# A start-up's sums moved between engines, two loads on another queue, and one VectorE step split in two

## The chip, the cores and the metric

The kernel runs as one program on the 8 cores of one Trainium2 chip, without traffic between them. Each core computes 128 of the 1024 output positions and does for it all the work on the positions before them. The metric is the device time of the slowest core in microseconds (us). The engines of a core are TensorE (PE in the rows, its weight loads PEld), VectorE (DVE), ScalarE (ACT), GpSimd (POOL) and SyncE (SP), which in this kernel issues the transfers.

## The reference, cut to what matters

```python
def reference(x, c, ada_w, ada_b, norm_mix_g, ...):
    cond = jax.nn.silu(c)
    mod = cond @ ada_w[l] + ada_b[l]
    sh1, sc1, g1, sh2, sc2, g2 = jnp.split(mod, 6, axis=-1)
    h = modulate(rms_norm(x, norm_mix_g[l]), sh1, sc1)
    proj = h @ w_in0
    ...
    # rwkv7_time_mix, on proj's last columns
    a = jax.nn.sigmoid(a0 + a_lo @ a_up)
    kk = heads(f32(k * k_k))
    kk = kk / jnp.maximum(jnp.linalg.norm(kk, axis=-1, keepdims=True), 1e-12)
    k = k * (1 + (a - 1) * k_a)
    y = rwkv7_scan(rh, heads(decay), kh, vh, -kk, kk * ah)
    ...
    x = x + g1[:, None, :] * mix
    h = modulate(rms_norm(x, norm_ffn_g[l]), sh2, sc2)
    x = x + g2[:, None, :] * conv_ffn(h, ffn_w_up[l], ffn_conv_w[l], ffn_conv_b[l], ffn_w_down[l])
```

x is 1024 positions by 1024 features, in float32. rms_norm divides each position by the root of the mean of its 1024 squares. k_a is a vector over features; "k's product" below is the multiplication of k by (1 + (a - 1) k_a).

## The kernel before

Work lies with features on the 128 partitions and positions along the free axis: X holds 8 feature tiles (`KT`) of 128 x 1024. The order of instructions on each engine is written out by hand, one program per engine, and semaphores tie them together (`need(engine, name, count)` waits until `name` has reached `count`). All transfers stand in one list on SyncE's queue; each engine runs its own list strictly in order.

The start. SyncE loads the vectors `vec`, X in four loads of two tiles, the first three constant matrices of `con` (identity, block ones, ones), and then weights: `wraw` (projection weights, one 128 x 1024 tile per output block n), `adat` and `adas` (rows of ada_w). ScalarE squares each X tile into one of the three places of `sqt` (L344). TensorE multiplies each squared tile by a matrix of ones and adds up in PSUM, in two halves of 512 columns (L1186 is the line of the helper that all matmuls go through); between the second and the third tile it also spreads the conditioning vector (`junk`) over the partitions. In the trace each float32 matmul stands as two records. After the eighth tile ScalarE makes `rstd` (L335, L357). VectorE normalises tile 0 (L685), computes its coefficients (L690, L693), ScalarE writes the rounded high part HI (L363) and the exact product X (L364), VectorE the low part LO (L703), and TensorE begins the projection with HI and LO of tile 0. Weights too are split into a rounded part `whi` (ScalarE, L351) and a low part `wlo`; the low part of block 0 is made by VectorE (L672), those of all later blocks by GpSimd (`split_lo`, L1094). While tile t+1 is being prepared, TensorE does `shift_mm` (matmuls of one column on `adas`) and `pre_block(0, t)`, `pre_block(1, t)`.

The units. After the projections the recurrence is solved in 8 units `it` (4 pairs of heads, 2 halves of 512 positions). In each of them VectorE masks products of TensorE into `Pm` (`joint(level, group)`, L918), copies XR (`xr_evac`, L887), advances the state (`state`, L880), and on the side prepares the next unit: a running sum (`decay_sum`, L749), `k_scaled` (L755, L757, and k's product L759), `kk_unit` (L763, L765). TensorE's `double(level, group)` waits for the mask of its level and group, and for XR. GpSimd turns masked blocks into triangular ones (L1153, L1155, L1158), subtracts the identity from Lm (L1165) and scales k for the next unit (L1121 to L1126), once `km` and `pexp` are there.

After the units come the output projection, the second norm and the convolutional FFN, in which TensorE runs nearly without a break.

Of the kernel before, what the change touches and what calls it, by code (L numbers as in the profile page):

```python
# [16 lines left out]
F32 = mybir.dt.float32  # L17
F32R = mybir.dt.float32r
ALU = mybir.AluOpType
# [35 lines left out]
DOTS = (6, 10, 14, 18, 22, 24, 28, 32, 32)  # L55
RUN = 3
AHEAD = 2
SHIFT_W = TOK + 2
G_TILE, K_TILE, V_TILE, Q_TILE, R_TILE = 0, 1, 2, 3, 7
SQ = 4  # L60
# [38 lines left out]
def build(nc, xF, xown, adaw0, adaw, vecs, consts, wpre, wown, loraw, wout, wffn, out):  # L99
    with ExitStack() as ctx:  # L100
        sems = {}

        def sem(name):
            if name not in sems:
                sems[name] = ctx.enter_context(nc.semaphore(name))
            return sems[name]

        def need(eng, name, count):

            if count > 0:  # L110
                eng.wait_ge(sem(name), count)
# [30 lines left out]
        LO = at("LO", 68, [P, KT, S], F32R)  # L142
        X = at("X", 100, [P, KT, S])
        adat, cond, junk = row(132, 0, 156, ("adat", [P, 4, D]), ("cond", [P, D]), ("junk", [P, D]))
        sqt, rstd, adas = row(156, 0, 192, ("sqt", [P, 3, S]), ("rstd", [P, S]), ("adas", [P, 4, D]))


        pl, *pkv = row(156, 0, 192, ("pl", [P, S]), *[(f"pkv{n}", [P, S]) for n in range(2 * NJ)])
# [107 lines left out]

        @block.sync
        def _(sp):
            sp.dma_start(vec[:, :], vecs).then_inc(sem("vec_in"), 16)
            for t in range(0, KT, 2):  # L260
                sp.dma_start(X[:, t:t + 2, :], xF[t:t + 2].rearrange("t p s -> p t s")).then_inc(sem(f"x_in{t // 2}"), 16)
                if t == 0:
                    sp.dma_start(con[:, 0:3 * P], consts[:, 0:3 * P]).then_inc(sem("sums_in"), 16)

            def load_ada(n):
                need(sp, "ada_used", n - 3)
# [5 lines left out]


            load_pre(0)
            load_pre(1)
            for t in range(KT):
                load_ada(t)
                need(sp, "ada_mm", t - 3)
                sp.dma_start(adas[:, t % 4, :], adaw0[t]).then_inc(sem(f"adas_in{t % 4}"), 16)
            load_pre(2)  # L280
            sp.dma_start(con[:, 3 * P:], consts[:, 3 * P:]).then_inc(sem("con_in"), 16)
            sp.dma_start(lw[0][:, :, :], loraw[0]).then_inc(sem("lw_in0"), 16)
# [44 lines left out]
        def _(act):  # L327
            SIGMOIDS, LOGS = "sigmoid_and_others", "natural_log_exp_and_others"

            logs = [0]  # L330

            def log(dst, src, **kw):
# [7 lines left out]
            act.preload_act_table_set(LOGS)  # L340
            for t in range(KT):
                act.wait_ge(sem(f"x_in{t // 2}"), 16)
                need(act, "ssq_mm", t - 2)
                act.activation(sqt[:, t % 3, :], X[:, t, :], ACT.Square).then_inc(sem("sq"), 1)  # L344
            act.wait_ge(sem("cond"), 3)
            act.activation(cond[:, :], two(0), ACT.Copy).then_inc(sem("cond"), 1)

# [4 lines left out]


            split_hi(0)
            act.wait_ge(sem("ssq_mm"), KT)
            log(rstd[:, :], two(4), bias=vec[:, V_EPS:V_EPS + 1], scale=1.0 / D)
            act.activation(rstd[:, :], rstd[:, :], ACT.Exp, scale=-0.5).then_inc(sem("rstd"), 1)  # L357
            split_hi(1)
# [290 lines left out]
        def _(dve):  # L649
# [18 lines left out]
                last = dve.tensor_scalar(junk[:, k * P:(k + 1) * P], ident, ccol[:, k:k + 1], None, ALU.mult)  # L668
            last.then_inc(sem("cond"), 1)

            dve.wait_ge(sem("whi_made"), 1)
            dve.tensor_tensor(wlo[0][:, :], wraw[0][:, :], whi[0][:, :].bitcast(F32), ALU.subtract).then_inc(sem("wlo_made"), 1)  # L672

            def ada(n):

# [34 lines left out]
            for t in range(KT):  # L710
                if t + 1 < KT:
                    ada(t + 1)
                    unit_x(t + 1)
                low_part(t)
                if t + 1 < KT:
                    coefficients(t + 1)


            def jcol(j, a):
# [31 lines left out]
            def k_scaled(it):  # L751
                j, par = unit(it)
                dve.wait_ge(sem("lora_ev"), it * 2 + 2)
                need(dve, "scaled", it * 3)
                step(dve.tensor_scalar(omka[:, :], jcol(j, J_KA), -1.0, 1.0, ALU.mult, ALU.add))  # L755
                done()
                step(dve.tensor_scalar(h["km"], aa[it], jcol(j, J_KA), omka[:, 0:1], ALU.mult, ALU.add))  # L757
                done()
                dve.tensor_tensor(h["km"], pk[j][:, toks(par)], h["km"], ALU.mult).then_inc(sem("km"), 1)  # L759

# [59 lines left out]


            k_scaled(0)
            squares_low(0)
            own_mix(G_TILE)
            kk_unit(0)
# [79 lines left out]
            for it in range(NU + 1):  # L905
# [76 lines left out]
                    break  # L982
                if nxt:
                    decay_sum(it + 1)
                if it and nxt:
                    k_scaled(it + 1)
                if it == 1:
                    attended(2)
                if it == 0:
                    scores(0)  # L990
                joint(0, 0)
                if it == 0:
                    k_scaled(1)
                joint(0, 1)
                xr_evac(it, 0, 1)
                for lev in range(NLEV):
                    if lev < NLEV - 1:
                        joint(lev + 1, 0)
                    if it == 0 and lev == 1:
                        scores(1)  # L1000
                    chain_s(pi, lev)
                    if lev < NLEV - 1:
                        joint(lev + 1, 1)
                    xr_evac(it, lev + 1, 1)
                    if it == 0 and lev == 3:
                        scores(2)
                    if it == 0 and lev == 1:
                        rk_product(j)
                    if nxt and lev == (1 if it == 0 or par else 0):
                        kk_unit(it + 1)  # L1010
                    if par and lev == 4 and it + 3 < NU:
                        lora_split(j + 2)
                    if it == 0 and lev and lev % 2 == 0:
                        probs_summed(lev // 2 - 1)
                        if lev == 4:
                            probs_summed(2)
                    if lev == 1 and not nxt:
                        ln_centre(0)
                    if it and lev == 0 and par == 0:
                        rk_product(j)  # L1020
                    if lev == (1 if it else 2) and par == 0:
                        keep(j)
                    if lev == 0 and par:
                        for hh in range(2):
                            dve.wait_ge(sem("ar_mm"), j + 1)
                            dve.tensor_tensor(aro[:, hh, :, :], ps[:, 7, 0:QCH * P].rearrange("p (c h t) -> p h c t", h=2, t=CH)[:, hh, :, :], bc(con[:, C_UP * P:C_UP * P + CH], QCH), ALU.mult).then_inc(sem("aro"), 1)
# [64 lines left out]
        def _(pool):  # L1091
# [4 lines left out]
            pool.wait_ge(sem("sums_in"), 16)  # L1096
            pool.tensor_copy(blk_r[:, :], cm(C_BLK))
            pool.tensor_copy(ident_r[:, :], ident).then_inc(sem("pads"), 1)
            pool.wait_ge(sem("wlo_made"), 1)
            for n in range(1, NPRE):  # L1100
                split_lo(n)

            pool.wait_ge(sem("pre_mm"), NPRE - 1)
# [80 lines left out]
        def _(pe):  # L1184
# [3 lines left out]
            pe.wait_ge(sem("sums_in"), 16)  # L1188
            pe.wait_ge(sem("pads"), 1)

            for t in range(KT):
                pe.wait_ge(sem("sq"), t + 1)
                for hf in range(2):
                    last = mm(ps[:, 4 + hf, :], ones, sqt[:, t % 3, hf * HALF:(hf + 1) * HALF], start=(t == 0), stop=(t == KT - 1))
                last.then_inc(sem("ssq_mm"), 1)
                if t == 1:
                    pe.wait_ge(sem("cond"), 2)
                    for k in range(KT):
                        last = mm(ps[:, k // 4, k % 4 * P:(k % 4 + 1) * P], ones, junk[:, k * P:(k + 1) * P], start=(k % 4 == 0))
                    last.then_inc(sem("cond"), 1)  # L1200


            pe.wait_ge(sem("cond"), 1)
# [625 lines left out]
```

## Time and profile before

| what | value |
|---|---|
| median of 3 runs | 597.03 us (596.57 to 597.31) |
| profiled execution, its own time | 597.49 us |
| span of its slowest core (6) | 595.7 us |
| spans of the 8 cores | cores 1 and 2: 586.3 and 587.2 us; the other six: 593.8 to 595.7 us |
| TensorE matmul busy | 558.4 us, 94% |
| VectorE, ScalarE, GpSimd busy | 422.5, 324.8, 219.5 us |
| chain that ended last | TensorE 81%, VectorE 10%, issue 4%, ScalarE 3% |

The span counts from a core's first to its last instruction; the execution's own time is 1.8 us above the span of its slowest core. All rows are of core 6 where no other is named. The granted clock is a share of TensorE's full 2.4 GHz: 0.50 is the level of 1.2 GHz.

### The profile page before, as it was taken

The numbers are of one execution on the slowest core, as the hardware profiler recorded it, in microseconds if no ns is written. First come the engines' busy times: TensorE is split into PE (matmuls) and PEld (weight loads), VectorE is DVE, ScalarE is ACT, GpSimd is POOL, SyncE is SP. The second block draws the span as 40 slices with busy tenths as digits, with TensorE's granted clock in tenths as the row PEclk, the third lists the DMA queues.
The fourth block names the chain that finished last, engine by engine and source line by source line (L and its number), as shares of the span: only waits on it lengthen the run. The fifth ranks groups of instructions, "written<-read, shape, count | busy, mean of one in ns | idle before, by whom it ended". The sixth has DMA issues, their size and how long they took to land.

```text
span 595.7 us, 10485 instructions; the slowest of 8 cores (586.3 to 595.7 us)
## 1 busy us (share of the span) xinstructions
PE 558.4 (94%) x3931; PEld 493.1 (83%) x3931; DVE 422.5 (71%) x838; ACT 324.8 (55%) x606; POOL 219.5 (37%) x165
## 2 busy tenths in 40 slices
PE   2959999999999999999999999999989889999996
PEld 1558888888898879888988989888988789999995
DVE  1176798998435878896889778885651346888886
ACT  4543534221345988689767977674732274444442
POOL 0010043312146475473737464564100035444442
PEclk9965999999999999999999999999999999999999
DMA  8976649975650001000100002000206099999910
GB/s 238 347 250 174 212 143 317 297 234 179 207 178 1 9 3 72 1 1 10 72 1 2 1 1 72 3 1 2 108 1 211 12 317 334 347 347 342 344 81 35
DMA packets 16545, 82.01 MB, mean 138 GB/s; under 512 B 1648, under 2 KB 2416, under 8 KB 13680
## 3 DMA queue, kind: packets, MB, share of 16 engines
q1 hardware_dynamic: 16496, 81.34, 41.3%
q8 instruction: 32, 0.52, 0.4%
q14 instruction: 17, 0.14, 0.1%
HBM read 80.81 MB, written 0.52 MB: 137 GB/s over the span
## 4 chain that ended last, share of the span: by engine, by line
PE 81%; DVE 10%; issue 4%; ACT 3%; DMA 1%; SPq 0%; DVEq 0%; POOL 0%; ACTq 0%
PE ps L1186 78%; DVE sh L880 2%; PE ps L1278 2%; DMA con<-consts 1%; DVE Pm L918 1%; DVE XR L887 1%; DVE sh L871 1%; PE ps L1485 1%; DVE Xf L937 1%; DVE t L765 0%; DVE kk L763 0%; DVE modA L690 0%; DVE Lm L927 0%; DVE km L757 0%; DVE Km L928 0%
## 5 line engine op out<-in xcount | busy, mean ns | idle before, releaser
L1180 POOL TENSOR_TENSOR dlo<-slot,dhi 128x1024 fp32r<-128x1024 f32 x22 | 52.2, 2372 | 113.8 <-ACT dhi L637 113.8
L1186 PEld LDWEIGHTS ps<-h,slot 128*128 128x128 f32 x704 | 82.0, 190 | 3.6 <-issue 1.7
L1186 PE MATMUL ps<-h,slot 128*128 128x130 f32 x704 | 82.5, 275 | 1.5 <-DVE h L1050 1.5
L487 ACT ACTIVATE XR<-ps 128x512 fp32r<-128x512 f32 x144 | 78.5, 594 | 9.5 <-PE ps L1186 8.1
L678 DVE SCALAR_TENSOR_TENSOR junk<-adat,cond 128x1024 f32<-128x1024 f32 x40 | 59.6, 1491 | 6.4 <-DMA adat<-adaw 4.3
L880 DVE SCALAR_TENSOR_TENSOR sh<-sh,pend,ps 64x64 f32<-64x64 f32 x128 | 35.7, 279 | 34.8 <-PE ps L1186 31.9
L1094 POOL TENSOR_TENSOR wlo<-wraw,whi 128x1024 fp32r<-128x1024 f32 x8 | 20.4, 2547 | 97.6 <-ACT whi L351 97.6
L1186 PE MATMUL ps<-XR,Pm 128*128 128x256 f32 (+1 forms) x320 | 54.3, 292 | 0.2 <-DVE XR L887 0.2
L1186 PE MATMUL ps<-HI,whi 128*128 128x512 f32 x144 | 47.0, 408 | 6.5 <-DVE LO L703 6.5
L1078 DVE TENSOR_TENSOR alo<-gu,ahi 128x128 fp32r<-128x128 f32 x22 | 45.6, 2074 | 0.8
L1186 PE MATMUL ps<-LO,whi 128*128 128x512 f32 x144 | 46.2, 403 | 0.0
L1186 PE MATMUL ps<-HI,wlo 128*128 128x512 f32 x144 | 46.1, 402 | 0.0
L1186 PE MATMUL ps<-Pm,XR 128*128 128x128 f32 x256 | 40.9, 282 | 3.9 <-DVE Pm L918 3.9
L1186 PEld LDWEIGHTS ps<-XR,Pm 128*128 128x128 f32 x320 | 43.0, 190 | 0.5 <-issue 0.3
L918 DVE TENSOR_TENSOR Pm<-ps,con 128x256 fp32r<-128x256 f32 x80 | 33.3, 421 | 14.1 <-PE ps L1186 13.1
L1153 POOL TENSOR_TENSOR Tr<-Lm,con 128x512 fp32r<-128x512 f32 x16 | 20.4, 1277 | 59.7 <-DVE Km L928 59.7
L642 ACT ACTIVATE gu<-ps,vec 128x128 f32<-128x128 f32 x44 | 17.7, 453 | 40.6 <-PE ps L1186 40.6
L477 ACT ACTIVATE vu<-ps 64x128 f32<-64x128 f32 x64 | 17.4, 271 | 39.0 <-PE ps L1186 38.0
L1186 PEld LDWEIGHTS ps<-Pm,XR 128*128 128x128 f32 x256 | 33.7, 191 | 5.3 <-DVE Pm L918 4.6
L1186 PEld LDWEIGHTS ps<-HI,whi 128*128 128x128 f32 x144 | 27.5, 196 | 11.7 <-issue 6.5
L887 DVE CAST XR<-ps 128x512 fp32r<-128x512 f32 x48 | 32.8, 683 | 0.7
L1186 PEld LDWEIGHTS ps<-HI,wlo 128*128 128x128 f32 x144 | 28.2, 196 | 6.2
(243 smaller groups left out, 1316.6 us busy)
## 6 DMA issues: line engine op xcount, KB each, us to landing
slot<-wffn SPq DMA_DIRECT2D x22, 1536.0 KB, 24.9
adat<-adaw SPq DMA_DIRECT2D x40, 512.0 KB, 6.2
wring<-wown SPq DMA_DIRECT2D x5, 1024.0 KB, 7.2
wraw<-wpre SPq DMA_DIRECT2D x9, 512.0 KB, 8.4
X<-xF SPq DMA_DIRECT2D x4, 1024.0 KB, 12.4
adas<-adaw SPq DMA_DIRECT2D x8, 512.0 KB, 12.6
wo<-wout SPq DMA_DIRECT2D x4, 1024.0 KB, 5.8
con<-consts SPq DMA_DIRECT2D x1, 736.0 KB, 10.3
```

The costliest lines, as they stand in the source:

```text
L477: act.activation(vu[ip % 2][own, c, :], ps[own, 6, (c % 2) * P:(c % 2 + 1) * P], ACT.Copy).then_inc(sem("u"), 1)
L487: act.activation(XR[:, 4 * g + 2 * b:4 * g + 2 * b + 2, :, :].rearrange("p a b c -> p (a b c)"), ps[:, 2 * g + b, :], ACT.Copy).then_inc(s ...
L642: act.activation(gu[:, 2 * (f % 2) + p, :], ps[:, f % 4, p * TOK + HALO:(p + 1) * TOK], ACT.Identity, bias=vec[:, c + 3:c + 4], scale=vec[ ...
L678: dve.scalar_tensor_tensor(out=junk[:, :], in0=adat[:, n % 4, :], scalar=1.0, in1=cond[:, :], op0=ALU.mult, op1=ALU.mult, accum_out=mod[:, ...
L880: dve.scalar_tensor_tensor(out=sh[d, c + 1, d], in0=sh[d, c, d], scalar=pend[ip % 3][d, c:c + 1], in1=ps[d, 6, o + d.start:o + d.stop], op ...
L887: dve.tensor_copy(XR[:, 4 * g + 2:4 * g + 4, :, :].rearrange("p a b c -> p (a b c)"), ps[:, 2 * g + 1, :]).then_inc(sem("xr_b"), 1)
L918: dve.tensor_tensor(firsts(Pm[lev][:, G4[g], :], lev), firsts(quad(4 + g), lev), firsts(bc(cm(C_LEV + lev), 4), lev), ALU.mult).then_inc(s ...
L1078: dve.tensor_tensor(alo[:, f % 3, :], gu[:, 2 * (f % 2), :], ahi[:, f % 3, :].bitcast(F32), ALU.subtract).then_inc(sem("act_made"), 1)
L1094: pool.tensor_tensor(wlo[n % 3][:, :], wraw[n % 3][:, :], whi[n % 3][:, :].bitcast(F32), ALU.subtract).then_inc(sem("wlo_made"), 1)
L1153: pool.tensor_tensor(Tr[par][:, G4[g], :], Lm[:, G4[g], :], bc(cm(C_OFF1), 4), ALU.mult).then_inc(sem("t0"), 1)
L1180: pool.tensor_tensor(dlo[:, f % 4, :], slots[f % RING][:, 2 * D:], dhi[:, f % 4, :].bitcast(F32), ALU.subtract).then_inc(sem("dlo"), 1)
L1186: return pe.matmul(dst, lhsT, rhs, start=start, stop=stop, skip_group_check=True)
```

## The change

Four things are edited.

1. `vec` and the first constants are issued by ScalarE, ahead of its first table load, and no longer by SyncE. On SyncE the second weight load (`load_pre(1)`) moves behind the first `adat` and `adas`.
2. `SUMMED = 5`: VectorE adds the squares of tiles 0 to 4 in place into `sqt[:, 0]` (four additions of 128 x 1024), and TensorE multiplies that sum and the tiles 5, 6 and 7 by ones: four tiles in place of eight. `sqt` has a fourth place. The spreading of the conditioning vector stands ahead of all sums.
3. The low part of block 1 (`wlo` 1) is made by VectorE, after the coefficients of tile 1, and no longer by GpSimd.
4. `k_scaled` loses its last instruction, which becomes `k_product`. For units 1 to 6 the order on VectorE was k_scaled, joint(0,0), joint(0,1), xr_evac; it becomes joint(0,0), k_scaled without the product, joint(0,1), xr_evac, k_product. In unit 0 nothing moves.

```diff
         @block.sync
         def _(sp):
-            sp.dma_start(vec[:, :], vecs).then_inc(sem("vec_in"), 16)
             for t in range(0, KT, 2):
                 sp.dma_start(X[:, t:t + 2, :], xF[t:t + 2].rearrange("t p s -> p t s")).then_inc(sem(f"x_in{t // 2}"), 16)
-                if t == 0:
-                    sp.dma_start(con[:, 0:3 * P], consts[:, 0:3 * P]).then_inc(sem("sums_in"), 16)
...
             load_pre(0)
-            load_pre(1)
             for t in range(KT):
                 load_ada(t)
                 need(sp, "ada_mm", t - 3)
                 sp.dma_start(adas[:, t % 4, :], adaw0[t]).then_inc(sem(f"adas_in{t % 4}"), 16)
+                if t == 0:
+                    load_pre(1)
...
+            act.dma_start(vec[:, :], vecs).then_inc(sem("vec_in"), 16)
+            act.dma_start(con[:, 0:3 * P], consts[:, 0:3 * P]).then_inc(sem("sums_in"), 16)
...
                 act.wait_ge(sem(f"x_in{t // 2}"), 16)
-                need(act, "ssq_mm", t - 2)
-                act.activation(sqt[:, t % 3, :], X[:, t, :], ACT.Square).then_inc(sem("sq"), 1)
+                need(act, "sq_sum", t - 3)
+                act.activation(sqt[:, (t - 1) % 3 + 1 if t else 0, :], X[:, t, :], ACT.Square).then_inc(sem("sq"), 1)
...
-            dve.wait_ge(sem("whi_made"), 1)
-            dve.tensor_tensor(wlo[0][:, :], wraw[0][:, :], whi[0][:, :].bitcast(F32), ALU.subtract).then_inc(sem("wlo_made"), 1)
+            for t in range(1, SUMMED):
+                dve.wait_ge(sem("sq"), t + 1)
+                need(dve, "sq_sum", t - 1)
+                dve.tensor_tensor(sqt[:, 0, :], sqt[:, 0, :], sqt[:, (t - 1) % 3 + 1, :], ALU.add).then_inc(sem("sq_sum"), 1)
+            def first_lows(n):
+                dve.wait_ge(sem("whi_made"), n + 1)
+                dve.tensor_tensor(wlo[n][:, :], wraw[n][:, :], whi[n][:, :].bitcast(F32), ALU.subtract).then_inc(sem("wlo_made"), 1)
+            first_lows(0)
...
                 if t + 1 < KT:
                     coefficients(t + 1)
+                if t == 0:
+                    first_lows(1)
...
-                if it and nxt:
-                    k_scaled(it + 1)
                 if it == 1:
                     attended(2)
                 if it == 0:
                     scores(0)
                 joint(0, 0)
+                if nxt:
+                    k_scaled(it + 1)
                 if it == 0:
-                    k_scaled(1)
+                    k_product(1)
                 joint(0, 1)
                 xr_evac(it, 0, 1)
+                if it and nxt:
+                    k_product(it + 1)
...
-            pool.wait_ge(sem("wlo_made"), 1)
-            for n in range(1, NPRE):
+            pool.wait_ge(sem("wlo_made"), 2)
+            for n in range(2, NPRE):
                 split_lo(n)
...
-            for t in range(KT):
-                pe.wait_ge(sem("sq"), t + 1)
+            pe.wait_ge(sem("cond"), 2)
+            for k in range(KT):
+                last = mm(ps[:, k // 4, k % 4 * P:(k % 4 + 1) * P], ones, junk[:, k * P:(k + 1) * P], start=(k % 4 == 0))
+            last.then_inc(sem("cond"), 1)
+            for t in range(SUMMED - 1, KT):
+                if t < SUMMED:
+                    pe.wait_ge(sem("sq_sum"), SUMMED - 1)
+                else:
+                    pe.wait_ge(sem("sq"), t + 1)
```

VectorE at the start, before: behind the spreading products (`junk`) it made `wlo` of block 0, then the first dot product on `adat`, tile 0 of X, and its coefficients.

```order
L668 TENSOR_SCALAR junk<-con,ccol 128x128 x8
L672 TENSOR_TENSOR wlo_61<-wraw_59,whi_60 128x1024
L678 SCALAR_TENSOR_TENSOR junk,mod<-adat,cond 128x1024
L685 TENSOR_TENSOR X<-X,rstd 128x1024
L690 SCALAR_TENSOR_TENSOR modA<-mod,sbias,vec 128x1
L693 TENSOR_TENSOR mod<-ps,vec 128x1
```

The same place of the changed kernel (its line numbers are higher by up to 11).

```order
L670 TENSOR_SCALAR junk<-con,ccol 128x128 x8
L676 TENSOR_TENSOR sqt<-sqt 128x1024 x4
L681 TENSOR_TENSOR wlo_61<-wraw_59,whi_60 128x1024
L689 SCALAR_TENSOR_TENSOR junk,mod<-adat,cond 128x1024
L696 TENSOR_TENSOR X<-X,rstd 128x1024
L701 SCALAR_TENSOR_TENSOR modA<-mod,sbias,vec 128x1
L704 TENSOR_TENSOR mod<-ps,vec 128x1
...
L714 TENSOR_TENSOR LO<-X,HI 128x1024
...
L681 TENSOR_TENSOR wlo_64<-wraw_62,whi_63 128x1024
```

Four additions have come in ahead of `wlo` 0, and `wlo` 1 (`wlo_64`) behind LO of tile 0.

VectorE in unit 2, before: behind the running sum (`cs`) stood all three instructions on `km`, and then the two masks of level 0.

```order
L871 COPY sh<-sh 128x128
L749 SCALAR_TENSOR_TENSOR cs<-con,sg_127 128x512
L755 TENSOR_SCALAR omka<-vec 128x1
L757 TENSOR_SCALAR km<-aa_128,vec,omka 128x512
L759 TENSOR_TENSOR km<-pkv_81,km 128x512
L918 TENSOR_TENSOR Pm_143<-ps,con 128x128x2 x2
L887 CAST XR<-ps 128x512
L918 TENSOR_TENSOR Pm_144<-ps,con 128x64x4
L880 SCALAR_TENSOR_TENSOR sh<-sh,pend_135,ps 64x64 x2
```

The same place of the changed kernel.

```order
L888 COPY sh<-sh 128x128
L762 SCALAR_TENSOR_TENSOR cs<-con,sg_127 128x512
L935 TENSOR_TENSOR Pm_143<-ps,con 128x128x2
L768 TENSOR_SCALAR omka<-vec 128x1
L770 TENSOR_SCALAR km<-aa_128,vec,omka 128x512
L935 TENSOR_TENSOR Pm_143<-ps,con 128x128x2
L904 CAST XR<-ps 128x512
L775 TENSOR_TENSOR km<-pkv_81,km 128x512
L935 TENSOR_TENSOR Pm_144<-ps,con 128x64x4
L897 SCALAR_TENSOR_TENSOR sh<-sh,pend_135,ps 64x64 x2
```

The first mask has moved ahead of all of `km`'s instructions, the second stands between the scaling and the product, and the product behind the copy of XR.

## Rows read from the trace of the kernel before

**Rows 1.** Timeline of the start: start us, us, engine, line, operation [idle before <-releaser].
```profile
0.72 0.38 SPq L259 DMA_DIRECT2D vec<-vecs  x1
1.16 0.42 SPq L261 DMA_DIRECT2D X<-xF  x1
...
10.74 6.30 PE L1186 MATMUL ps<-sqt,con 128*128 128x512 f32 x8 [10.74 <-POOL ident_r L1098]
...
13.61 2.04 ACT L344 ACTIVATE sqt<-X 128x1024 f32<-128x1024 f32 x2 [3.11 <-DMA X<-xF]
...
18.66 10.47 PE L1186 MATMUL ps<-sqt,con 128*128 128x512 f32 x24
...
31.40 1.22 DVE L685 TENSOR_TENSOR X<-X,rstd 128x1024 f32<-128x1024 f32 x1 [2.01 <-ACT rstd L357]
32.46 2.36 POOL L1094 TENSOR_TENSOR wlo<-wraw,whi 128x1024 fp32r<-128x1024 f32 x1 [21.82 <-ACT whi L351]
32.54 2.29 DVE L690 SCALAR_TENSOR_TENSOR modA<-mod,sbias,vec 128x1 f32<-128x1 f32 x1
...
38.83 0.21 DVE L690 SCALAR_TENSOR_TENSOR modA<-mod,sbias,vec 128x1 f32<-128x1 f32 x1
...
39.06 1.19 PE L1186 MATMUL ps<-HI,whi 128*128 128x512 f32 x2 [6.47 <-DVE LO L703]
```

**Rows 2.** Line L261, the third load of X alone: its issue, and issue to landing.
```profile
L261 SPq DMA_DIRECT2D X<-xF x1: 1243/1243/1243, 2.6 to 2.6; - x1
...
DMA to landing us min/median/max: 13.4/13.4/13.4
```

**Rows 3.** All cores: span and mean granted clock of TensorE.
```profile
core 1: 586.3 us, clock 0.991
...
core 6: 595.7 us, clock 0.980
```

**Rows 4.** Stretches: us, busy by engine, then granted clock, DMA share, GB/s.
```profile
5.00:10.00 5.00, 0.00 (x0) 0.00 (x0) 0.00 (x0) 1.51 (x2) 0.00 (x0) 1.00 0.98 314
...
39.00:50.00 11.00, 10.94 (x40) 9.81 (x40) 8.05 (x17) 4.75 (x4) 0.00 (x0) 0.50 0.66 214
...
56.00:58.00 2.00, 2.00 (x16) 1.91 (x14) 0.00 (x0) 0.00 (x0) 0.00 (x0) 0.75 0.85 212
```

**Rows 5.** Core 1: TensorE's first two groups of work, and a stretch as in rows 4.
```profile
9.52 5.09 PE L1186 MATMUL ps<-sqt,con 128*128 128x512 f32 x8 [9.52 <-POOL ident_r L1098]
36.64 1.19 PE L1186 MATMUL ps<-HI,whi 128*128 128x512 f32 x2 [5.95 <-DVE LO L703]
39.00:41.00 2.00, 2.00 (x17) 1.90 (x15) 1.61 (x4) 0.16 (x1) 0.00 (x0) 0.83 0.53 107
```

**Rows 6.** Timeline of unit 2, around the first masks.
```profile
256.63 0.64 PE L1186 MATMUL ps<-Tr,XR 128*128 128x128 f32 x4
257.08 0.61 DVE L757 TENSOR_SCALAR km<-aa,vec,omka 128x512 f32<-128x512 f32 x1
257.37 2.55 POOL L1165 TENSOR_TENSOR Lm<-Lm,con 128x1024 f32<-128x1024 f32 x1
257.72 2.75 DVE L759 TENSOR_TENSOR km<-pkv,km 128x512 f32<-128x512 f32 x1
260.50 0.76 DVE L918 TENSOR_TENSOR Pm<-ps,con 128x256 fp32r<-128x256 f32 x2
260.98 0.66 PE L1186 MATMUL ps<-Pm,XR 128*128 128x128 f32 x4 [1.15 <-DVE Pm L918]
262.43 0.59 DVE L880 SCALAR_TENSOR_TENSOR sh<-sh,pend,ps 64x64 f32<-64x64 f32 x2 [0.25 <-PE ps L1186]
```

**Rows 7.** Timeline of unit 3, GpSimd and VectorE around the same place.
```profile
287.57 2.07 POOL L1155 TENSOR_TENSOR Tr<-Tr,con 128x512 fp32r<-128x512 f32 x1
288.66 1.27 DVE L757 TENSOR_SCALAR km<-aa,vec,omka 128x512 f32<-128x512 f32 x1
292.84 0.43 DVE L918 TENSOR_TENSOR Pm<-ps,con 128x256 fp32r<-128x256 f32 x1 [1.07 <-PE ps L1186]
```

More of the change, by code:

```diff
@@ L57 @@
 AHEAD = 2
+SUMMED = 5
 SHIFT_W = TOK + 2
@@ L144, in build @@
         adat, cond, junk = row(132, 0, 156, ("adat", [P, 4, D]), ("cond", [P, D]), ("junk", [P, D]))
-        sqt, rstd, adas = row(156, 0, 192, ("sqt", [P, 3, S]), ("rstd", [P, S]), ("adas", [P, 4, D]))
+        sqt, rstd, adas = row(156, 0, 192, ("sqt", [P, 4, S]), ("rstd", [P, S]), ("adas", [P, 4, D]))
         pl, *pkv = row(156, 0, 192, ("pl", [P, S]), *[(f"pkv{n}", [P, S]) for n in range(2 * NJ)])
@@ L354, in _ @@
             split_hi(0)
-            act.wait_ge(sem("ssq_mm"), KT)
+            act.wait_ge(sem("ssq_mm"), 1)
             log(rstd[:, :], two(4), bias=vec[:, V_EPS:V_EPS + 1], scale=1.0 / D)
@@ L757, in k_scaled, with k_product @@
                 step(dve.tensor_scalar(h["km"], aa[it], jcol(j, J_KA), omka[:, 0:1], ALU.mult, ALU.add))
+            def k_product(it):
+                j, par = unit(it)
                 done()
@@ L822, in _ @@
             k_scaled(0)
+            k_product(0)
             squares_low(0)
@@ L1189, in _ @@
             pe.wait_ge(sem("pads"), 1)
-            for t in range(KT):
-                pe.wait_ge(sem("sq"), t + 1)
-                for hf in range(2):
[L1194 to L1200, printed above, removed]
+            pe.wait_ge(sem("cond"), 2)
[7 more added lines that the diff above has]
+                    pe.wait_ge(sem("sq"), t + 1)
+                for hf in range(2):
+                    last = mm(ps[:, 4 + hf, :], ones, sqt[:, 0 if t < SUMMED else (t - 1) % 3 + 1, hf * HALF:(hf + 1) * HALF],
+                              start=(t < SUMMED), stop=(t == KT - 1))
+            last.then_inc(sem("ssq_mm"), 1)
             pe.wait_ge(sem("cond"), 1)
```

## The prediction, written before the changed kernel ran

> **What bounds the kernel now.** I read the spans of all cores first, then the page's chain, then the timeline of the start, the granted clock in stretches, and one unit of each parity. The chain is TensorE's for 81% of the span, and TensorE is busy 94%, so an edit pays only where TensorE stands still or runs slowly. At the start that is so twice. It begins its sums at 10.74 and ends them at 29.13 (18.66 + 10.47), and then, but for the one-column products, it waits until 39.06, 6.47 us of it with nothing at all [rows 1]. And it comes out of that wait at the low clock: 0.50 from 39 to 50, and 0.75 over 56 to 58, so that full clock is back at 57.0, 17.9 us after the first product [rows 4]. Core 1 got it back at 39.7 (0.83 over 39 to 41), 3.1 us after its first product [rows 5], and its span is 9.4 us shorter than core 6's [rows 3]: whatever is won at the start goes through to the end, since no later stage swallowed core 1's lead. In the units the page's chain passes through VectorE; TensorE waits 1.15 us for the first mask in unit 2 [rows 6], and the same in units 4 and 6.
>
> **Sums.** Before, 24 records of full-clock sums took 10.47 us, 0.436 each [rows 1]. The first 8 took 6.30 in place of 3.49: at half speed an excess of 2.81 means a low clock for the first 5.6 us. Core 1's 5.09 means 3.2 us [rows 5]. Four tiles are 16 records, 6.98 us at full clock. But they can't begin at 10.7 any more: they wait for the sum of five tiles, and tile 4 comes with the third load of X, which was issued at 2.6 and landed 13.4 later, at 16.0 [rows 2]. Behind it stand one square (two took 2.04, so 1.04 with its hand-over), one addition (a two-input operation of this size takes 1.22) and some 0.1 of semaphores: 18.4 [rows 1]. The other three additions are over by then, as tiles 2 and 3 are squared by 15.65. The loads go out earlier: X's first issue moves from 1.16 to the 0.72 of `vec` [rows 1]. It is not clear that this reaches the third load, since the transfer engines are 98% busy from 5 us on at 314 GB/s [rows 4] and the bytes ahead of it stay the same. I take 0.3 of the 0.44 (bounds 0 and 0.44 if the two queues share evenly, and a loss of 1.0 if the split costs X its place), so the sums begin at 18.1. TensorE has idled until then but for some 2 us of spreading, so it starts at the low clock again; I take core 6's 5.6 us: 6.98 + 2.8 = 9.8, end at 27.9 in place of 29.13. **Gain 1.2** (3.2 us low: 8.6 and a gain of 2.4; low to the end: 14.0 and a loss of 3.0). The trace agrees only in part with a rule that bears on the queues: by the Trainium skill ("Trainium Kernel Development and Optimization", Key Constraints) queues of several engines share the same 16 transfer engines, and issuing from several saves only the issue time. By that rule the sum would have at most the 0.44 of the first issue, or about 0.1 more gain than I take.
>
> **The low part.** L690, one column wide, took 2.29 us beside GpSimd's subtraction (32.46 to 34.82), and 0.21 in the next round, with GpSimd idle [rows 1]. With that subtraction gone L690 takes 0.21. **Gain 2.1**, all on the path: coefficients, HI, X, LO and the product follow each other. The same subtraction now takes VectorE 1.2 us behind LO of tile 0. From 39 to 50 VectorE is busy 8.05 of 11.0 us while TensorE is busy 10.94 [rows 4]; the new work fits into its idle 2.9, cost 0 (1.2 if it did not). The first product of block 1 comes only after all of block 0's and eight one-column products. If the cover were gone, LO of tile 1 would be late next. `wraw` 1 lands two transfers later, behind `adat` and `adas`; ScalarE takes it up only behind `rstd`, at some 30. ScalarE's two issues come before its table load and end near 1.6, the table at 2.9, while `vec` is there at about 3.4: 0.
>
> So the first product comes 3.3 us earlier, at 35.8. From there the order on TensorE is as it was, so I take the same 17.9 us until full clock.
>
> **The units.** In unit 2, TensorE's product for the first mask is there at 257.27, but VectorE is in `km`, whose product takes 2.75 us, to 260.47, beside GpSimd's L1165 (257.37 to 259.92) [rows 6]. Now the mask goes first and ends near 257.7. That frees TensorE to do double(0,0) at once. But the scaling, L757, then comes up at some 257.8, when L1165 has begun. L757 took 0.61 when it got in ahead of L1165 [rows 6] and 1.27 in unit 3, where it began while L1155 ran [rows 7]: it is held too. By the Trainium skill ("SBUF — State Buffer", Who interferes with whom) a tensor_scalar that uses both ports, and an operation with two inputs in SBUF, exclude a GpSimd operation, and whichever starts first keeps the ports to its end; the two durations agree. By that rule the edit has its effect on one mask only.
>
> With L757 held until L1165 ends (259.75, as L757 no longer delays it) and 0.53 more, the second mask starts at 260.3, the copy of XR at 260.65, the product at 261.25, the next mask at 261.85 and the state at 262.2. Before, the state started at 262.43 after 0.25 of waiting for TensorE [rows 6]; from there VectorE works without pause until TensorE waits for it again. So 0.24 of the 1.15 is left, three times (units 2, 4, 6): **gain 0.7**. If L757 were not held, all of the 1.15 would go: 3.5. In odd units the first mask already waited for TensorE and there is a pause of 1.07 before the second [rows 7], into which the scaling fits when GpSimd lets it; the product after XR uses up the waits that follow. Cost 0, at worst the 0.6 of one held scaling three times, 1.8.
>
> **Sum.** 1.2 + 2.1 + 0.7 = 4.0 us. Against the profiled execution's 597.49 that is 593.5 (span 591.7). It lay 0.46 above the median of the runs, so I forecast **593.0 us**.
>
> **Rivals.** (a) L757 is not held: 3.5 in place of 0.7 in the units, 590.2; for it speaks only that the L757 of unit 2 overlapped L1165 by 0.3 us. (b) The sums gain nothing, since X's third tile lands later or the clock rises late: 1.2 to 2.5 us less, about 595. (c) The order in the units costs up to 1.8 in the odd ones and gives nothing in the even ones: 595.5. (d) Slower: full clock comes back later after the first product. Each us more of low clock costs 0.5 us of TensorE's work. To turn 4.0 of gain into a loss of 1.2 it takes 10.4 us more of it; at 12 us more the time is 599.0. Against it: the order on TensorE behind the first product is unchanged. For it: core 1 and core 6 differ by 14.8 us in just this, without any difference in their program. (e) Full clock comes back early on all eight cores, as on core 1: about 585; six of eight spans before were within 2 us of the longest, so unlikely.
>
> **How the numbers follow.** Forecast 0.55, (a) 0.15, (b) 0.13, (c) 0.09, (d) 0.04, (e) 0.04. A difference of 0.2%, 1.2 us, is about what a measurement of this kernel can tell from none; the bounds of that are 595.8 and 598.2. The forecast's own bounds are 591.5 to 594.5 (low clock of 3.2 us or somewhat over 5.6, X 0 to 0.44 earlier). The range 590.0 to 595.6 takes in most of (a), (b) and (c). Faster by over 0.2%: 0.90 (the forecast, (a), (e), nearly all of (b) and two thirds of (c)); within 0.2%: 0.06; slower: 0.04.
>
> **What the changed profile would show.** The sums begin near 18.1, with `sqt` additions of about 1.2 us, and end near 27.9; VectorE's modA (one column) takes 0.2 us; GpSimd makes no low part before 60 us; the first product is at 35.8 and the clock is back near 53.7. In units 2, 4 and 6 the scaling of `km` takes over 2 us beside L1165's counterpart, and TensorE's wait for the first mask is gone, with a shorter wait for XR or the state in its place. The forecast is wrong if TensorE's first product is not some 3 us earlier, if the slowest core's low clock lasts much longer than 17.9 us, or if the scaling in the even units takes 0.6.

## The result and the profile after

The changed kernel takes **592.66 us** (median of 9 runs) against 597.17 for the kernel before (10 runs, same chip): ratio 0.9924, 95% interval 0.9914 to 0.9934, so 4.5 us faster. Forecast were 593.0 us and a gain of 4.0. The profiled execution took 592.49 us. Its spans (core: us from first to last instruction, mean granted clock of TensorE):

```profile
core 1: 588.3 us, clock 0.982
...
core 6: 590.7 us, clock 0.976
```

Core 6 is the slowest again, 5.0 us under its span before [rows 3]. Core 1, the shortest before, has lost 2.0 us: its low clock behind the sums ended at 51.2 us, where it had ended at 39.7. The time is set by the slowest core: in one execution of the kernel before, six cores had spans of 586.3 to 588.6 us and the time was still 597.54. The page's head and chain of core 6:

```profile
PE 554.5 (94%) x3915; PEld 492.6 (83%) x3915; DVE 421.3 (71%) x843; ACT 324.1 (55%) x606; POOL 214.6 (36%) x164
...
PE 83%; DVE 8%; ACT 3%; issue 3%; DMA 3%; SPq 0%; DVEq 0%; ACTq 0%
```

The timeline of the start on core 6 (start, duration, engine, line, operation, tiles, in brackets the idle time before and what ended it) answers to [rows 1]:

```profile
0.72 0.45 ACTq L329 DMA_DIRECT2D vec<-vecs  x1
0.73 2.68 SPq L261 DMA_DIRECT2D X<-xF  x4
7.51 0.21 ACT L341 ACTIVATE ccol<-vec 128x8 f32<-128x8 f32 x1 [4.52 <-DMA vec<-vecs]
11.50 1.73 DVE L670 TENSOR_SCALAR junk<-con,ccol 128x128 f32<-128x128 f32 x8 [3.73 <-DMA con<-consts]
13.37 3.47 PE L1205 MATMUL ps<-junk,con 128*128 128x128 f32 x16 [13.37 <-DVE junk L670]
16.80 2.00 ACT L346 ACTIVATE sqt<-X 128x1024 f32<-128x1024 f32 x2 [1.30 <-DMA X<-xF]
17.89 1.23 DVE L676 TENSOR_TENSOR sqt<-sqt 128x1024 f32<-128x1024 f32 x1 [0.75 <-ACT sqt L346]
19.16 8.83 PE L1205 MATMUL ps<-sqt,con 128*128 128x512 f32 x16 [2.33 <-DVE sqt L676]
27.83 4.79 PE L1205 MATMUL ps<-ccol,adas 128*128 128x1 f32 x32
31.41 0.21 DVE L701 SCALAR_TENSOR_TENSOR modA<-mod,sbias,vec 128x1 f32<-128x1 f32 x1
35.82 1.21 DVE L681 TENSOR_TENSOR wlo<-wraw,whi 128x1024 fp32r<-128x1024 f32 x1
35.85 1.19 PE L1205 MATMUL ps<-HI,whi 128*128 128x512 f32 x2 [3.23 <-DVE LO L714]
```

The vectors, now on ScalarE's queue, are there at 7.5 us in place of 3.4. The sums start at 19.16 and end at 27.99 (over the eight cores the ends are 25.3 to 28.3, and the first products 33.1 to 36.2). The one-column operation that had been held takes 0.21 us. TensorE's first product starts at 35.85 in place of 39.06, and VectorE's new subtraction (L681) lies beside it. The same core in stretches of 8 us (busy time and instructions of each engine, granted clock, DMA share, GB/s):

```profile
20.00:28.00 8.00, 8.00 (x18) 3.40 (x16) 2.37 (x3) 3.86 (x4) 0.00 (x0) 0.80 1.00 351
28.00:36.00 8.00, 4.77 (x32) 4.72 (x33) 5.48 (x12) 5.50 (x6) 0.00 (x0) 0.63 0.97 341
36.00:44.00 8.00, 8.00 (x27) 7.06 (x28) 6.83 (x12) 4.12 (x4) 0.00 (x0) 0.50 0.75 255
44.00:52.00 8.00, 8.00 (x28) 6.94 (x27) 5.85 (x12) 2.99 (x3) 0.00 (x0) 0.50 0.44 155
52.00:60.00 8.00, 8.00 (x48) 7.18 (x48) 4.39 (x11) 2.38 (x2) 0.00 (x0) 0.88 0.97 256
```

The low level, 1.2 GHz, again covers the first tiles of the first blocks, as in [rows 4]: 27 and 28 instructions in 8 us, where 48 fit into the 8 us from 52 on. Where it sets in can be worked out from the granted clock: 0.63 over 28 to 36 means that it fell at 30.1, amid the one-column products (27.83 to 32.62) and 2.5 us ahead of the 3.23 us in which TensorE has nothing at all. Before the change it fell at 33.1, by this row of the same core:

```profile
33.00:34.00 1.00, 0.00 (x0) 0.00 (x0) 1.00 (x1) 0.00 (x0) 1.00 (x1) 0.55 1.09 348
```

It lasted 23.9 us both times, 33.1 to 57.0 and 30.1 to 54.0. Unit 2, to be read beside [rows 6]:

```profile
254.19 0.42 DVE L935 TENSOR_TENSOR Pm<-ps,con 128x256 fp32r<-128x256 f32 x1 [0.29 <-PE ps L1205]
254.27 2.37 POOL L1184 TENSOR_TENSOR Lm<-Lm,con 128x1024 f32<-128x1024 f32 x1
254.71 2.21 DVE L770 TENSOR_SCALAR km<-aa,vec,omka 128x512 f32<-128x512 f32 x1
256.84 0.41 DVE L935 TENSOR_TENSOR Pm<-ps,con 128x256 fp32r<-128x256 f32 x1
257.18 0.67 DVE L904 CAST XR<-ps 128x512 fp32r<-128x512 f32 x1
257.78 0.68 DVE L775 TENSOR_TENSOR km<-pkv,km 128x512 f32<-128x512 f32 x1
258.00 0.63 PE L1205 MATMUL ps<-Pm,XR 128*128 128x128 f32 x4 [0.15 <-DVE XR L904]
```

The mask comes first and TensorE's wait for it is gone; the scaling (L770) is held beside GpSimd's L1184 and takes 2.21 us. How long a unit takes is read from an operation that each unit has once, the `kk` product; here its two starts around unit 2, before and after:

```profile
235.29 0.68 DVE L763 SCALAR_TENSOR_TENSOR kk<-nrm,kk 128x512 f32<-128x512 f32 x1
263.99 0.68 DVE L763 SCALAR_TENSOR_TENSOR kk<-nrm,kk 128x512 f32<-128x512 f32 x1
```

```profile
232.17 0.68 DVE L779 SCALAR_TENSOR_TENSOR kk<-nrm,kk 128x512 f32<-128x512 f32 x1
260.26 0.68 DVE L779 SCALAR_TENSOR_TENSOR kk<-nrm,kk 128x512 f32<-128x512 f32 x1
```

28.70 us became 28.09. Units 4 and 6 gain the same 0.6, an odd unit takes 35.72 in both, and these lengths are the same on all eight cores to 0.04. So 3.1 us come from the start (235.29 against 232.17) and 1.9 from the units.

### The profile page after: what moved, and what is told of

Read it like the earlier page. It is cut to its first block, busy times and chain, and to the rows that moved or that the text cites. A ratio compares the mean times of both kernels' runs of the same rounds, so it can differ in the third digit from the quotient of the medians.

```text
span 590.7 us, 10459 instructions; the slowest of 8 cores (588.0 to 590.7 us)
## 1 busy us (share of the span) xinstructions
PE 554.5 (94%) x3915; PEld 492.6 (83%) x3915; DVE 421.3 (71%) x843; ACT 324.1 (55%) x606; POOL 214.6 (36%) x164
## 4 chain that ended last, share of the span: by engine, by line
PE 83%; DVE 8%; ACT 3%; issue 3%; DMA 3%; SPq 0%; DVEq 0%; ACTq 0%
PE ps L1205 79%; DMA X<-xF 3%; PE ps L1300 2%; DVE sh L897 2%; DVE XR L904 1%; PE ps L1507 1%; DVE Pm L935 1%; DVE kk L779 1%; DVE t L781 1%; DVE y L1104 0%; PE ps L1363 0%; ACT pe L466 0%; ACT L596 0%; ACT HI L365 0%; DVE LO L714 0%
## 5 line engine op out<-in xcount | busy, mean ns | idle before, releaser
L1113 POOL TENSOR_TENSOR wlo<-wraw,whi 128x1024 fp32r<-128x1024 f32 x7 | 18.0, 2565 | 95.5 <-ACT whi L353 95.5
L1097 DVE TENSOR_TENSOR alo<-gu,ahi 128x128 fp32r<-128x128 f32 x22 | 43.5, 1975 | 0.8
L1172 POOL TENSOR_TENSOR Tr<-Lm,con 128x512 fp32r<-128x512 f32 x16 | 20.5, 1279 | 59.2 <-DVE Km L945 59.2
L1205 PEld LDWEIGHTS ps<-Pm,XR 128*128 128x128 f32 x256 | 33.7, 192 | 2.1 <-issue 1.3
L1205 PEld LDWEIGHTS ps<-LO,whi 128*128 128x128 f32 x144 | 28.2, 196 | 6.2
## 6 DMA issues: line engine op xcount, KB each, us to landing
con<-consts SPq DMA_DIRECT2D x1, 736.0 KB, 10.2
```

Source lines behind the costliest of these rows:

```text
L1097: dve.tensor_tensor(alo[:, f % 3, :], gu[:, 2 * (f % 2), :], ahi[:, f % 3, :].bitcast(F32), ALU.subtract).then_inc(sem("act_made"), 1)
L1113: pool.tensor_tensor(wlo[n % 3][:, :], wraw[n % 3][:, :], whi[n % 3][:, :].bitcast(F32), ALU.subtract).then_inc(sem("wlo_made"), 1)
L1172: pool.tensor_tensor(Tr[par][:, G4[g], :], Lm[:, G4[g], :], bc(cm(C_OFF1), 4), ALU.mult).then_inc(sem("t0"), 1)
L1205: return pe.matmul(dst, lhsT, rhs, start=start, stop=stop, skip_group_check=True)
```

## The experiments

Twelve kernels in three groups, each group on one chip with the kernel before beside it. On the second group's chip (`summed4`, `even_late`, `no_scaling`, `busy_wait`) every kernel, the one before too, ran with the granted clock at 0.81 from about 475 us on, on most cores, and the kernel before took 17 us more; there I compare with the kernel before on that chip (614.5 us) and read the start and the units from the trace, which end ahead of 475 us.

**Each half alone.** `units_only` is the kernel before with the new order in the units; `start_only` the changed kernel without it:

```diff
-                if it and nxt:
-                    k_scaled(it + 1)
                 joint(0, 0)
+                if nxt:
+                    k_scaled(it + 1)
                 joint(0, 1)
                 xr_evac(it, 0, 1)
+                if it and nxt:
+                    k_product(it + 1)
```

> The kernel before with the fourth part alone (masks ahead of k's product, the scaling after the first joint product); queues, sums and low parts as before. Theory: the offset between the two traces grows by 0.63 us in each of units 2, 4 and 6 and by nothing in the odd ones, so this part is worth 1.9 us by itself: 595.3 us against 597.2 before. Rival: its worth is the 0.24 us a unit that was forecast (0.7 us, 596.5), and the rest of the offset comes from something that the earlier start sets off later. The stretch of unit 2 must show L1165's neighbour on VectorE held for about 2.2 us and a wait of TensorE of about 0.15 us, as in the changed kernel.

> The changed kernel with the fourth part undone: its start (queues, five summed tiles, second low part on VectorE), then the units as before. Theory: the first product of the first block starts at 35.8 us as in the changed kernel and the units show their waits of 1.1 us again, so 594.5 us: 1.9 above the changed kernel, 2.7 to 3.2 below the one before. Rival: the parts are not additive, since the units' waits depend on transfers that the start moved; then the sum of this gain and that of the units alone differs from 4.5 us by more than 0.5.

Measured: units alone 595.84 us, ratio 0.9971 (0.9960 to 0.9983), 1.7 us; start alone 595.02, ratio 0.9961 (0.9948 to 0.9974), 2.3 us by the ratio; the kernel before 597.55. The unit lengths are 28.09 in the one and 28.71 in the other. Together 4.0, the whole 4.5: additive within the intervals, and the units' part is 1.7 by the time and 1.9 by the unit lengths, not the 0.7 forecast. The first products of `start_only` come at 35.5 to 37.6 us, not all at 35.8: its sums take 8.6 to 10.2 us, with the same instructions as in the changed kernel, where they take 7.1 to 8.9.

**The low part back on GpSimd.**

```diff
-                if t == 0:
-                    first_lows(1)
-            pool.wait_ge(sem("wlo_made"), 2)
-            for n in range(2, NPRE):
+            pool.wait_ge(sem("wlo_made"), 1)
+            for n in range(1, NPRE):
```

> The changed kernel with the second block's low part made on GpSimd again, all else as changed. Theory: GpSimd's subtraction falls beside VectorE's low part of the first tile and holds it, as in the kernel before (2.29 us for the 0.21 us operation), so the first product starts 2.1 us later and the kernel takes 594.7 us. Rival: the low clock ends by the state of the units, not by time since the first product, or the start's queues decide alone; then this costs under 0.5 us (593.0).

Measured: 594.18 us, ratio 0.9943 (0.9930 to 0.9956), between the two expectations. Its slowest core, 7:

```profile
19.86 8.93 PE L1203 MATMUL ps<-sqt,con 128*128 128x512 f32 x16 [1.91 <-DVE sqt L676]
32.12 2.36 POOL L1111 TENSOR_TENSOR wlo<-wraw,whi 128x1024 fp32r<-128x1024 f32 x1 [19.32 <-ACT whi L353]
32.20 2.30 DVE L701 SCALAR_TENSOR_TENSOR modA<-mod,sbias,vec 128x1 f32<-128x1 f32 x1
38.73 1.19 PE L1203 MATMUL ps<-HI,whi 128*128 128x512 f32 x2 [5.84 <-DVE LO L714]
```

L701 is held again, and from the end of the sums (28.79) to the first product it is 9.94 us, against 7.86 (27.99 to 35.85) in the changed kernel: 2.1 us, as forecast. The time shows 1.1 of it (0.9943 against 0.9924); the two intervals leave 0.2 to 2.1, so it may be all. On this core full clock is back at 54.2, 15.5 us after the first product, where core 6 of the changed kernel had it 18.1 us after: a later first product does not put off the clock by as much. Over the eight cores the low clock ends at 40 to 54 us here and at 50 to 54 in the changed kernel, although the first products are later (37.2 to 38.7). Nor does a longer wait with nothing make it longer: core 7 waits 5.84 us here and has a low clock of 20.5 us (33.7 to 54.2), core 6 of the changed kernel waits 3.23 and has 23.9.

**The queues.** Vectors and first constants back on SyncE's queue:

```diff
-            act.dma_start(vec[:, :], vecs).then_inc(sem("vec_in"), 16)
-            act.dma_start(con[:, 0:3 * P], consts[:, 0:3 * P]).then_inc(sem("sums_in"), 16)
...
+            sp.dma_start(vec[:, :], vecs).then_inc(sem("vec_in"), 16)
```

> The changed kernel with the vectors and the first constants back on SyncE's queue, at their old places. Theory: in the changed kernel vectors landed at 7.5 us instead of 3.4, the constants at 11.4 instead of 10.1 and the third load of X at 16.8 instead of 16.1, because transfers of two queues share the engines; on one queue the squares and sums start 0.7 to 1.0 us earlier, which gives 592.0 us if the clock goes the same way, and 592.7 if the sums then meet the low clock for longer (8.8 us in the changed kernel, up to 9.8 as forecast). Rival: the split queues save SyncE's issues as I forecast, 0.3 us, and this kernel is slower, 593.0.

Measured: 593.09 us, ratio 0.9929 (0.9917 to 0.9941): no difference. On core 6:

```profile
3.81 0.21 ACT L341 ACTIVATE ccol<-vec 128x8 f32<-128x8 f32 x1 [1.81 <-DMA vec<-vecs]
19.70 9.99 PE L1205 MATMUL ps<-sqt,con 128*128 128x512 f32 x16 [4.02 <-DVE sqt L676]
37.54 1.19 PE L1205 MATMUL ps<-HI,whi 128*128 128x512 f32 x2 [3.73 <-DVE LO L714]
```

The vectors are back at 3.8, but my theory that the split cost X its place falls: the third load of X lands at a median of 16.6 us over the eight cores here, 16.5 in the changed kernel and 16.1 before, with 1.0 to 1.5 between the cores of any one of them. What I had read from one core was its scatter. The move costs the vectors 4 us and the constants, for which the spreading waits, about 1 us (10.3 here on core 6, 11.5 in the changed kernel). The sums wait for X all the same, and X gains nothing.

**Four tiles summed by VectorE.**

```diff
-SUMMED = 5
+SUMMED = 4
```

> The changed kernel with four tiles' squares summed by VectorE and four by TensorE, ten products of 512 columns in place of eight. Theory: TensorE then starts its sums on the second load of X, two operations of ScalarE earlier, at about 16 us in place of 19.2, but the last tile's square ends at the same time and its products wait for it; ten products at low clock (1.7 us each by the changed trace's 9.8 to 10 us for eight partly at half speed) end no earlier than 28 us, so 0 to 0.5 us either way, 592.7. Rival: the sums are bound by TensorE's own work from an early start, and end up to 2 us earlier, as the last square (about 24.5 us) allows: 591. It also tells how much of the start depends on the clock.

Measured: 608.30 us, ratio 0.9897 (0.9873 to 0.9921). The rival's earlier end is there: ten products start at 17.38 on core 3 and end at 26.23, with the first block's product at 34.08. Over the eight cores the median of the first product is 34.0, against 35.2 in the changed kernel: 1.2 us, not 2.

```profile
17.38 8.85 PE L1208 MATMUL ps<-sqt,con 128*128 128x512 f32 x20 [0.62 <-DVE sqt L679]
34.08 1.19 PE L1208 MATMUL ps<-HI,whi 128*128 128x512 f32 x2 [2.83 <-DVE LO L717]
```

All eight cores start them at 16.1 to 17.6 (18.1 to 19.5 with five), and on six of them the low clock that follows ended at 36 to 43 us in place of 50 to 54. I had priced these products at the low clock; nearly all ran at the high one.

**The scaling of `km`.** `even_late` puts it behind the second XR copy in units 2, 4 and 6, `no_scaling` leaves it out there:

```diff
-                if nxt:
+                late = it and par == 0 and nxt
+                if nxt and not late:
                     k_scaled(it + 1)
...
                 xr_evac(it, 0, 1)
+                if late:
+                    k_scaled(it + 1)
```

> The changed kernel with the scaling of km in units 2, 4 and 6 put behind the second XR evacuation, where GpSimd's tensor operation has ended; the odd units as changed. Theory: the second XR evacuation no longer waits behind the held 2.2 us scaling; the rest of TensorE's wait of 0.15 us a unit goes, but what the scaling delayed is by now nearly off the path, so 0.1 to 0.2 us a unit, 0.3 to 0.6 in all: 592.2. Rival: the k's product that follows is then late for the next state product and this loses 0.5 us a unit: 594.2.

> The changed kernel without the scaling of km in units 2, 4 and 6 (its factor and its added term are left out of the computation of units 3, 5 and 7). Theory: what is left of the hold beside GpSimd costs the path 0.15 us a unit, so 592.2. Rival: the held scaling still carries 0.5 us a unit and more, as forecast (1.5 us, 591.2): TensorE's wait of 0.15 us would then understate it.

Measured: 608.99 and 607.52 us against 614.52 before (no interval for either). The `kk` starts of unit 2 on core 1, first `even_late`, then `no_scaling`:

```profile
231.25 0.68 DVE L779 SCALAR_TENSOR_TENSOR kk<-nrm,kk 128x512 f32<-128x512 f32 x1
259.02 0.68 DVE L779 SCALAR_TENSOR_TENSOR kk<-nrm,kk 128x512 f32<-128x512 f32 x1
```

```profile
231.26 0.68 DVE L780 SCALAR_TENSOR_TENSOR kk<-nrm,kk 128x512 f32<-128x512 f32 x1
258.55 0.68 DVE L780 SCALAR_TENSOR_TENSOR kk<-nrm,kk 128x512 f32<-128x512 f32 x1
```

27.77 and 27.29 against 28.09: the hold still costs 0.32 us a unit, the scaling as a whole 0.8 (without the scaling an odd unit takes 0.15 more). TensorE's one wait of 0.15 understated both, as the rival of the second had it.

**Keeping TensorE busy ahead of the first product.** Every core whose low clock ended by 42 us had a span of 583 to 587 us, so I filled the thin stretch of one-column products ahead of the first product. The extra products write a bank that the next block overwrites:

```diff
                     last = mm(ps[:, 6 + t % 2, 0:1], adas[:, t % 4, k * P:(k + 1) * P], ccol[:, k:k + 1], start=(k == 0), stop=(k == KT - 1))
+                    if (t, k) in ((0, 3), (1, 3), (1, 5)):
+                        mm(ps[:, 2, :], ones, sqt[:, 1, 0:HALF])
                 last.then_inc(sem("ada_mm"), 1)
+                if t == 1:
+                    mm(ps[:, 2, :], ones, sqt[:, 1, 0:HALF])
```

> The changed kernel with four extra products of 512 columns (ones by a tile of squares, into a bank that the next block overwrites; the result is not read) among TensorE's shift products, which stand between its sums and the first block's first product: TensorE is then busy for most of its wait of 3.23 us. Theory: the low clock that sets in at 29 to 33 us on every core follows this thin stretch, and cores whose low clock ended at 39 to 42 us in the runs so far had spans of 583 to 587 us against 590 to 593; if the stretch is filled, the low clock starts later or ends earlier on most cores: 585 to 590 us. Rival A: the low clock is set by what comes behind the first product (TensorE waits for each tile's low part until about 60 us), and nothing changes, 592.7. Rival B: the extra products only make the shifts late and cost 1 us, 593.7.

Measured: 602.69 us, ratio **0.9812** (0.9788 to 0.9835); the first unit's `kk` starts at 155.3 to 157.8 us in place of 161.9 to 164.7. Then the combinations, and the changed kernel once more beside them; `even_busy` is `even_late` with these four products, `even_busy4` the same with `SUMMED = 4`, and `busy_before` the kernel before with seven, four of them behind the second tile's shift products:

> The changed kernel itself, unaltered, on the chip of this call, so that the kernels beside it can be compared with it and not only with the one before. In the call before, the clock fell to 0.81 from 475 us on with every kernel, and put 10 to 16 us on each. Both theories expect the ratio 0.992 to the kernel before.

> The changed kernel with both things that helped: four extra products of TensorE in its thin stretch (results not read) and the scaling of km behind the second XR evacuation in units 2, 4 and 6. Theory: the low clock between 30 and 54 us is gone on most cores and short on the rest (first unit reached at 155.3 to 157.8 us in place of 161.9 to 164.7), which is 7 us; each even unit takes 27.8 us in place of 28.1, which is 1.0 us: 584.7 us on a chip that doesn't fall to 0.81. Rival: TensorE working at full clock so early makes the chip fall to 0.81 sooner or on more cores, and the whole comes to 590 or more.

> The kernel of the other label with both helpers, and with four tiles' squares summed by VectorE in place of five. Theory: in the run with four tiles the sums of TensorE started 1.8 us earlier and the first product at 34.1 us in place of 35.8, so this gains 1 to 1.7 us on top: 583.5 us. Rival: with the clock kept up, the sums are bound by the last tile's square and not by TensorE, and this changes under 0.5 us.

> The kernel before the change with seven extra products of 512 columns among TensorE's shift products, three more than in the changed kernel since its wait is 6.5 us there (results not read). Theory: its low clock of 20 to 24 us goes as in the changed kernel, so it takes 589 us and the start's parts of the change are then worth 2 to 3 us still; the gain by the clock doesn't depend on the change. Rival: the longer wait for the first product's low part lets the clock fall all the same, and it takes 597.

| kernel | median us | ratio to before (597.97 us) | 95% interval |
|---|---|---|---|
| changed | 593.25 | 0.9926 | 0.9913 to 0.9939 |
| even_busy | **585.27** | **0.9789** | 0.9775 to 0.9803 |
| even_busy4 | 586.48 | 0.9811 | 0.9792 to 0.9829 |
| busy_before | 592.98 | 0.9919 | 0.9899 to 0.9940 |

`even_busy` beats both kernels. TensorE's start on its core 0, and core 6 in stretches:

```profile
18.93 8.57 PE L1208 MATMUL ps<-sqt,con 128*128 128x512 f32 x16 [2.53 <-DVE sqt L676]
27.34 0.95 PE L1208 MATMUL ps<-ccol,adas 128*128 128x1 f32 x8
28.15 1.10 PE L1208 MATMUL ps<-sqt,con 128*128 128x512 f32 x2
29.09 1.84 PE L1208 MATMUL ps<-ccol,adas 128*128 128x1 f32 x16
...
35.36 0.70 PE L1208 MATMUL ps<-HI,whi 128*128 128x512 f32 x2 [0.85 <-DVE LO L714]
```

```profile
28.00:36.00 8.00, 7.20 (x41) 4.91 (x39) 5.28 (x11) 5.49 (x5) 0.00 (x0) 1.00 0.97 325
36.00:44.00 8.00, 7.96 (x51) 7.21 (x52) 7.70 (x17) 4.76 (x4) 0.00 (x0) 1.00 0.97 318
44.00:52.00 8.00, 8.00 (x53) 7.17 (x52) 7.58 (x14) 4.72 (x4) 0.00 (x0) 1.00 1.01 296
```

The first product is not earlier (35.4 to 36.5 us over the cores), but on the five cores at full clock it takes 0.70 us in place of 1.19 for the pair, and from 36 on TensorE does 51 to 53 instructions in 8 us where it did 27 and 28. Five of the eight cores have no low clock behind their sums, three a short one of 3.4 to 6.8 us. The first unit's `kk` starts at 156.0 to 157.4 us, in the changed kernel beside it at 162.9 to 166.0. Of the 8.0 us measured 0.97 are the units', so that 7 are the clock's. The rival, a chip that falls to 0.81 sooner, did not come on this chip.

`even_busy4` gains nothing more: seven cores have a low clock of 3.4 to 10.2 us, and where it falls amid the extra products these are late themselves. The one core without it ends its sums last, at 27.7, the others at 25.5 to 26.9, which suggests that four products are too few behind an early end; no run with more of them beside four tiles shows it. `busy_before` shows on core 4 what late extra products can cost:

```profile
36.91 5.89 PE L1186 MATMUL ps<-sqt,con 128*128 128x512 f32 x8
42.24 1.03 PE L1186 MATMUL ps<-HI,whi 128*128 128x512 f32 x2
```

The clock fell at 31.1, and the four products behind the shifts, 3.7 us at full clock on core 3, took 5.9 and put off the first real one to 42.2. It gains 5.0 us, not the 9 of the theory nor the 0 of the rival. Its three cores without a low clock reach the first unit's `kk` at 157.2 to 159.7, those of `even_busy` at 156.0 to 157.2: at full clock the start of the change is still worth about 2 us.

## Why the prediction was right, and where not

- **Sums: the sum came out by two misses that cancel.** The end was forecast at 27.9 and is 27.99 on core 6. The start was to be 18.1 and is 19.16, all of it from the third load, which landed at 16.8 and not at 15.7 (the step from there to the sums, forecast at 2.36, took 2.36). The term "0.3 of the 0.44" can't be told from nothing: the third load lands at a median of 16.5 with the split queues and 16.6 without, and `one_queue` takes 0.3 us longer by the ratio, with intervals of 0.6 to 0.7 us either way. By the Trainium skill ("Trainium Kernel Development and Optimization", Key Constraints) several queues save only the issue time. The runs agree as far as they can tell: the 0.3 us lie under the 0.44 of the first issue, and within the noise of none. The length was to be 9.8 us and is 8.83, since the spreading products, now right ahead of the sums, had raised the clock for a while (0.80 over 20 to 28 us, where I had taken a cold start). That it fits is luck: the same sums took 7.13 us on cores 1 and 4, 8.8 to 8.9 on the other six, and up to 10.2 in `start_only`.
- **Low part: right.** 0.21 us for the held 2.29, and `low_on_gpsimd` gives back 2.1 on the path. The new subtraction on VectorE cost nothing.
- **First product** 35.85 for 35.8; **full clock** at 53.95 for 53.7. The second hit rests on a step that doesn't hold. I had counted the low clock from the first product, but on core 6 it sets in earlier, at 33.1 before and 30.1 after, and lasts 23.9 us each time; the 3.0 us of its earlier fall happen to be near the 3.2 of the earlier product. "The same 17.9 us" is not a rule: 18.1 here, 15.5 in `low_on_gpsimd`, 15.3 in `one_queue` (52.8 on core 6, with its first product at 37.54), and 3.1 on core 1 before [rows 5].
- **Units: mechanism right, size wrong.** The scaling is held, as forecast from [rows 7]. By the Trainium skill ("SBUF — State Buffer", Who interferes with whom) the operation that starts first keeps the ports to its end, and the trace agrees: the mask starts 0.20 us after L1184's end at 256.64. I had added 0.53 of scaling after the release and put the mask 0.55 behind it. These 0.35 us are nearly all of the step from 0.24 to 0.61 a unit. The term of 0.7 us measures 1.9 (`units_only`: 1.7). Together with the start's 3.1 us for the 3.3 forecast this is why the gain is 4.5 to 5.0 us and not 4.0.
- **Odd units: right,** 35.72 us in both.
- **Rivals.** (a) did not come; `even_late` shows what an unheld scaling brings, 0.93 in place of 0.61 a unit, so 2.8 us and not the 3.5 that I had put on it. (b) and (c) did not come. (d) did not: the low clock took no longer. (e) did not by this change; it is what the four extra products did. The Trainium skill ("TensorE: Matmul & The Clock Gate", HAM oscillation — how this bites in real kernels) says that waits for data between the tiles of a loop brought TensorE's clock down to half, and that such a loop is to be arranged so that TensorE stays busy. The runs agree in that a thin stretch and a wait filled gave 7 us; but on core 6 the clock had fallen before the wait of 3.2 us, while TensorE still did one-column products.

What stays open: why on one core the low clock behind the sums is short and on another long, with the same program; the runs show only that filling the thin stretch ahead of it shortens or removes it. They don't tell either which part counted, the one-column stretch or the wait behind it, since the extra products fill both.

## What to carry over

Where TensorE runs slowly behind a thin stretch and a wait, price both: here a first product 3.2 us earlier gave 3.1 us, while the low clock was 20.5 to 23.9 us long on every core, and four products whose results nobody reads gave 7. Look where the clock falls, and not only where it comes back. Extra products must end before the real one can start even at half clock. The wait of an engine at one instruction understates what a held operation costs a stage; the distance between two landmarks that each stage has once shows it to 0.04 us.

## What the runs showed of the hardware

- A held VectorE operation ends right after its holder: L770 ended 0.28 us after L1184, though alone, in `even_late`, it takes 0.55.
- Of two small transfers on ScalarE's queue beside SyncE's large ones, the vectors landed 4 us later than on one queue (7.5 for 3.8 us) and the constants 1 us later (11.5 for 10.3, both on core 6), with X unchanged.
- The same instructions at the start run at another clock from core to core of one execution: in the changed kernel the sums took 7.13 us on cores 1 and 4 and 8.8 to 8.9 on the others.
- One chip granted 0.81 from 475 us on, with any of these kernels, on most cores; the profiled executions on the other chips show no such stretch. Core 3 of `busy_wait`:

```profile
440.00:470.00 30.00, 25.22 (x193) 22.11 (x192) 10.04 (x39) 10.23 (x33) 0.00 (x0) 1.00 0.51 162
480.00:590.00 110.00, 110.00 (x717) 105.04 (x716) 78.69 (x133) 39.18 (x76) 45.54 (x20) 0.81 0.70 241
```
